# Order of work on VectorE and ScalarE in the expert loop of a diffusion layer

**Profile.** One profiled execution on the slowest core, in us unless ns is written; L12 is line 12 of the kernel. 1 busy time (PEld: TensorE's weight loads), 2 busy tenths in 40 slices (PEclk: granted clock), 3 DMA queues, 4 the chain that ended last, 5 costly groups with the idle time before them and its releaser, 6 DMA issues.

```text
span 3671.1 us, 58994 instructions
## 1 busy us (share of the span) xinstructions
PE 3492.4 (95%) x20872; PEld 3090.0 (84%) x20872; DVE 2836.4 (77%) x3738; ACT 1178.4 (32%) x1917; POOL 1152.9 (31%) x1002
## 2 busy tenths in 40 slices
PE   7999999999996999997899999999999999999996
PEld 3688888888885876467899999999999999999995
DVE  2566665666566225989799999999999999999997
ACT  1222322322332221119433333333333333333331
POOL 1444444444442523211222222222222222222231
PEclk9999999999998999999999999999999999999998
DMA  9444434434434423225999999999999999999995
GB/s 384 168 139 142 131 116 146 137 126 140 137 126 168 176 80 126 103 80 173 344 376 368 379 367 379 368 375 373 365 379 367 379 370 365 381 367 378 368 371 222
DMA packets 233659, 957.82 MB, mean 261 GB/s; under 512 B 23050, under 2 KB 64618, under 8 KB 158210
## 3 DMA queue, kind: packets, MB, share of 16 engines
q1 hardware_dynamic: 171730, 541.78, 39.9%
q0 software_dynamic: 55296, 402.68, 28.6%
q10 hardware_dynamic: 6576, 12.65, 1.1%
HBM read 918.06 MB, written 33.65 MB: 259 GB/s over the span
## 4 chain that ended last, share of the span: by engine, by line
DVEq 21%; DVE 18%; issue 6%; ACT 5%; PE 3%; ACTq 0%
DVEq L2179 20%; DVE Ub L2177 6%; DVE acc_r L2188 3%; ACT UH L1304 3%; DVE UL L1309 2%; DVE acc_x L2188 2%; DVE VL L1329 1%; DVE acc_d L2172 1%; DVE GB L2134 1%; ACT AHa L2072 1%; PE PS L2005 1%; PE PS L2006 1%; PE PS L2007 1%; ACT coef L2078 0%; ACT coef L2080 0%
## 5 line engine op out<-in xcount | busy, mean ns | idle before, releaser
L2006 PE MATMUL PS<-AL,VH 128*128 128x320 f32 x2048 | 637.6, 311 | 0.0
L1337 PE MATMUL PS<-xl,UH 128*128 128x320 f32 x2016 | 622.9, 309 | 0.0
L1338 PE MATMUL PS<-xh,UL 128*128 128x320 f32 x2016 | 622.9, 309 | 0.0
L1336 PE MATMUL PS<-xh,UH 128*128 128x320 f32 x2016 | 622.4, 309 | 0.0
L398 PE MATMUL PS<-hH,WH 128*128 128x512 f32 (+1 forms) x1312 | 479.0, 365 | 1.1 <-ACT mvT L667 1.0
L399 PE MATMUL PS<-hL,WH 128*128 128x512 f32 (+1 forms) x1312 | 461.1, 351 | 0.0
L400 PE MATMUL PS<-hH,WL 128*128 128x512 f32 (+1 forms) x1312 | 460.8, 351 | 0.0
L1958 POOL DMA_INDIRECT Vb<-peer_v,stage x192 | 212.0, 1104 | 753.0 <-DVE acc_r L2188 504.8
L1958 POOL DMA_INDIRECT Ub<-peer_u,stage x192 | 227.8, 1187 | 598.7 <-DVE Ub L2177 561.5
L2006 PEld LDWEIGHTS PS<-AL,VH 128*128 128x128 f32 x2048 | 387.8, 189 | 0.2 <-issue 0.2
L2005 PE MATMUL PS<-AHa,VH 128*128 128x320 f32 x1024 | 325.1, 317 | 64.0 <-DVE acc_d L2172 27.5
(11 more groups left out here) (344 smaller groups left out, 7174.4 us busy)
## 6 DMA issues: line engine op xcount, KB each, us to landing
VR<-peer_vt SPq DMA_DIRECT2D x256, 512.0 KB
UR<-peer_ut SPq DMA_DIRECT2D x126, 1024.0 KB
AW<-wada SPq DMA_DIRECT2D x128, 512.0 KB, 3.8
WR<-wseq SPq DMA_DIRECT2D x224, 256.0 KB, 2.6
wr<-wmod SPq DMA_DIRECT2D x32, 1024.0 KB, 10.2
gates_dram<-GS SPq DMA_DIRECT2D x10, 2048.0 KB, 8.9
GB<-gates_dram SPq DMA_DIRECT2D x31, 640.0 KB
oR<-wout SPq DMA_DIRECT2D x32, 512.0 KB, 3.3
```

The source lines that it names most:

```text
L1336: pe.matmul(dst, high[:, j % 2, k, :], xh[:, k, :], start=(k == 0), stop=False)
L1337: pe.matmul(dst, high[:, j % 2, k, :], xl[:, k, :], start=False, stop=False)
L1338: last = pe.matmul(dst, low[:, j % 2, k, :], xh[:, k, :], start=False, stop=(k == KT - 1))
L2006: pe.matmul(low, VH[:, slot, j, cols], AL[:, :, b, :], start=False, stop=False)
```

**Timings so far.**

| | us |
|---|---|
| median of 3 runs | 3674.06 |
| lowest and highest run | 3669.34, 3677.08 |
| span of the profiled execution | 3671.1 |
| PE busy | 3492.4 (95%) |
| DVE busy | 2836.4 (77%) |
| ACT busy | 1178.4 (32%) |
| POOL busy | 1152.9 (31%) |

**Task.**

```python
def peer_ffn(h, lp):
    ...
    def one_block(args):
        xb, eb, gb = args
        act = jnp.einsum('td,ted->te', xb, u_tab[eb]).astype(jnp.float32)
        act = jax.nn.gelu(act, approximate=False) * gb
        return jnp.einsum('te,ted->td', act.astype(xb.dtype), v_tab[eb])
```

**Patch.** Five edits in the expert loop. The drain behind each dot goes, and with it the semaphore `s_act`; a weighing on ScalarE waits for the dot's own semaphore, `s_udone`. ScalarE copies U block 1 ahead of weighing 0 and U block 3 ahead of weighing 3. VectorE does the first addition ahead of the first dot. The gating of the next turn is cut in two: the products go ahead of weighted row 4, and the low parts (`low_first`) stay behind the last addition. ScalarE's copy of the gated values then has a wait of its own for the outputs of the turn before (`s_po`).

```diff
                     def keep_high(s, i):
 
                         act.wait_ge(s_gm, 2 * s + i + 1)
+                        if not (isinstance(s, int) and s == 0):
+                            act.wait_ge(s_po, KT * s)
                         if i == 0:
...
                     def weigh_dot(s, i):
-                        act.wait_ge(s_act, ROWS * s + i + 1)
+                        act.wait_ge(s_udone, GROUP + ROWS * s + i + 1)
...
-                        v_high(act, s, 2); v_high(act, s, 3); weigh(0)
+                        v_high(act, s, 2); v_high(act, s, 3)
                         if more: u_high(act, s + 1, 1)
+                        weigh(0)
...
                             dense_gelu(act, s + 1, 0); dense_gelu(act, s + 1, 1)
+                            u_high(act, s + 1, 3)
                         weigh(3)
                         if more:
-                            u_high(act, s + 1, 3); v_high(act, s + 1, 0); v_high(act, s + 1, 1)
+                            v_high(act, s + 1, 0); v_high(act, s + 1, 1)
...
                         gated(s, 0, GROUP).then_inc(s_gm, 1)
                         gated(s, 2, 1).then_inc(s_gm, 1)
+
+                    def low_first(s):
                         dve.wait_ge(s_gh, 2 * s + 1)
                         low(0, GROUP).then_inc(s_m, 1)
                         dve.wait_ge(s_gh, 2 * s + 2)
...
                                                  accum_out=dots[:, i:i + 1]).then_inc(s_udone, 1)
-                        dve.drain().then_inc(s_act, 1)
...
-                        v_low(dve, s, 2); v_low(dve, s, 3); dot(0); adds(s, 0)
-                        if more: u_low(dve, s + 1, 1)
+                        v_low(dve, s, 2); v_low(dve, s, 3); adds(s, 0); dot(0)
+                        u_low(dve, s + 1, 1)
...
-                        if more: v_low(dve, s + 1, 1)
+                        v_low(dve, s + 1, 1)
+                        gate_first(s + 1)
                         row(4)
-                        adds(s, 3); gate_first(s + 1)
+                        adds(s, 3); low_first(s + 1)
                         dot(5)
                         gate_last(s + 1)
```

More of the change, by code:

```diff
@@ L1875, in program @@
         s_udone, s_vdone = sem("u_rows_used"), sem("v_rows_used")
-        s_act, s_dgelu = sem("dots_done"), sem("dots_weighted")
+        s_dgelu = sem("dots_weighted")
         s_gb, s_gm, s_gh = sem("gates_loaded"), sem("dots_gated"), sem("gated_high_parts")
@@ L2215, in turn @@
                             return
-                        v_low(dve, s, 2); v_low(dve, s, 3); dot(0); adds(s, 0)
-                        if more: u_low(dve, s + 1, 1)
+                        v_low(dve, s, 2); v_low(dve, s, 3); adds(s, 0); dot(0)
+                        u_low(dve, s + 1, 1)
                         row(0); v_low(dve, s, 4); dot(1); v_low(dve, s, 5); row(1); adds(s, 1)
-                        if more: u_low(dve, s + 1, 2)
+                        u_low(dve, s + 1, 2)
                         dot(2); v_low(dve, s, 6); row(2); v_low(dve, s, 7); dot(3); adds(s, 2)
-                        if more: u_low(dve, s + 1, 3)
+                        u_low(dve, s + 1, 3)
                         row(3)
-                        if more: v_low(dve, s + 1, 0)
+                        v_low(dve, s + 1, 0)
                         dot(4)
-                        if more: v_low(dve, s + 1, 1)
+                        v_low(dve, s + 1, 1)
+                        gate_first(s + 1)
                         row(4)
-                        adds(s, 3); gate_first(s + 1)
+                        adds(s, 3); low_first(s + 1)
                         dot(5)
@@ L2237, in _ @@
                             dve.drain().then_inc(s, 1)
-                    gate_first(0); gate_last(0)
+                    gate_first(0); low_first(0); gate_last(0)
                     turn(0, 0, 0, True, True)
```

**After the run.** The kernel now needs 1.8% less time.

The changed kernel takes 3612.64 us (median of four runs; 3608.20 to 3614.81) against 3675.57 us before (here also four runs; 3669.34 to 3678.60). The medians differ by 63 us, or 1.7%. The ratio of the two times, with its 95% interval, is 0.9824 (0.9811 to 0.9838).

What follows compares the result with a forecast made beforehand. TensorE, the fullest engine, was taken as the bound: its idle 1.42 us a turn over 31 turns gave 44 us, of which about 0.8, 36 us, was counted on for full DMA queues: 3638 us, range 3622 to 3666 us.

Steps and rivals of the forecast that it cites:

- VectorE stops setting the pace and TensorE should find its inputs ready: Expert loop: VectorE's idle time a turn falls from 3.5 us to about 1 us of need, so TensorE's waits end.
- The bound of 1.42 us a turn: Expert loop: the most the change can take is TensorE's idle time, 58.11 - 56.69 = 1.42 us a turn.
- The last two turns: End of the expert loop: not treated apart; the sum took 1.42 us for each of 31 turns, 44 us.
- The discount to 0.8 of the sum: Expert loop's transfers: they would need 381 GB/s, just above the 380 shown, so 36 us of 44 us was counted on.
- The feared way to a slower kernel: ScalarE's earlier copies of U blocks 1 and 3 wait for data, delaying weighings: 0.5 us more a turn, 3690 us; slower 0.06.
- TensorE's two stops: Expert loop: TensorE's idle time ends on VectorE, 26.8 us behind the addition into acc_d, 20.8 us behind the gating's low part.
- 0.21 us of idle time behind each of six dots: VectorE in the expert loop: idle time where a drain stood behind each dot, which the change takes away.

**Why the prediction was right in direction and too small.**

The forecast was 3638 us (3622 to 3666); measured were 3612.6 us. A turn is one of the 32 passes of the expert loop. Before the change VectorE's own chain of work and idle time, 58.1 us a turn, set the pace, and not TensorE. The change took two kinds of idle time out of that chain. One lay behind the drains. The other lay behind ScalarE's copies of U blocks, which stood after its weighings (the Gelu and gate that it applies to VectorE's dots). The kernel then ran against TensorE's own matmuls, 56.1 us a turn. With these two parts alone the kernel took 3615.5 us.

- **"VectorE stops setting the pace and TensorE should find its inputs ready": right.** From 1900 to 3500 us TensorE's waits fell from 43 us in 53 stops to 3.9 us in 3. The waits of VectorE for U copies fell from 41.8 to 24.0 us and those for the gated copy from 11.0 us to none.
- **The bound of 1.42 us a turn was too small; this is the step that failed first.** The forecast held that no more than TensorE's idle time could be won, and took it as 58.11 - 56.69 us, with matmul busy time for TensorE's work. The turn fell by 2.06 us. Matmuls start every 0.146 us but are shown as 0.31 us long, so each stop hides part of itself behind the modelled end of the last matmul, and the first one after a stop is followed only 0.25 us later. One stop in the kernel before (start, duration, instruction):

```profile
2636.85 0.31 PE L1337 MATMUL PS<-xl,UH 128*128 128x320 f32 x1
2637.00 0.31 PE L1338 MATMUL PS<-xh,UL 128*128 128x320 f32 x1
2638.09 0.42 PE L2005 MATMUL PS<-AHa,VH 128*128 128x320 f32 x1 [0.79 <-DVE AL L2138]
2638.34 0.31 PE L2006 MATMUL PS<-AL,VH 128*128 128x320 f32 x1
```

  The profile gives it 0.79 us. By starts it cost 2638.34 - 2637.00 - 2 x 0.146 = 1.05 us. Counted so, the stops from 2300 to 3100 us make 26.4 us, or 1.9 us a turn. The busy time of the weight loads, 56.16 us in the same stretch, would have given 58.11 - 56.16 = 1.95 us a turn and 60 us. The Trainium skill (Trainium Kernel Development and Optimization, Performance Expectations) warns of this: "matmul busy time (the `TensorMatrix` row) is a bad metric for how close a kernel is to roofline", and names the busy share of weight loads as a good one. By that rule, the trace agrees, with 1.95 against a measured 2.06 us.
- **The last two turns were counted like the others.** They hold seven gathered pairs in place of six. VectorE bounds them even after the change: they last 60.6 and 59.2 us, and it is busy for 58.4 us in each. There its own saving counts, 6.2 us and not 2 x 1.42 = 2.8.
- **The discount to 0.8 of the sum for full DMA queues was wrong.** The forecast feared that the transfers could not pass the 380 GB/s of a late stretch of the kernel before. That was not a ceiling: after the change the loop moves 386 GB/s for 1200 us, with a busy share of 0.96. Together: the forecast had 44 us less a discount of 9, which is 35. The larger stops add 29 x 0.64 = 19 us, the last turns 3 us and the discount 9 us, and 1 us was lost outside the turns. That makes the 65 us by which the profiled executions differ (3671.1 against 3606.5); the medians differ by 63.
- **The feared way to a slower kernel began, and cost nothing.** It was that ScalarE, copying U earlier, finds blocks not yet landed and holds up the weighings behind them. ScalarE does wait for blocks of U, 209.9 us in 55 waits from 1900 to 3500 us, against 1.3 us in 4 before. But after the change VectorE waits only 24.0 us for the copies, within the time that it has to spare beside TensorE: it is busy for 385 of 400 us.
- **Which parts paid.** Alone, dropping the drains brings 35 us (3639.8 against 3674.4), moving the copies 42 us (3631.9), splitting the gating 16 us (3657.9), and moving the addition costs 42 us (3716.8). Drains and copies together reach 3615.5 us, all parts but the addition 3614.3 us, the whole change 3612.6 us. The forecast gave the addition credit for one of TensorE's two stops (26.8 us in 28 turns). That misreads the wait: VectorE was the bound, so serving TensorE earlier within VectorE's turn shortens nothing, and here it took the work away that had covered VectorE's own wait for a copy (0.8 us, then 2.6 us). This misreading did not show in the total, because the copies and the drains alone were enough to reach TensorE's pace.
- **One reading was loose.** The forecast put 0.21 us of idle time behind each of six dots. It is 0.21 us behind three of them and 0.28 to 0.38 us behind the two ahead of an addition; behind the sixth, ahead of the gating, it is about 0.14 us. No term of its sum rests on this.

Whether TensorE's 56.1 us a turn includes something of the traffic beside it was not tried by a run of its own. Between stops its matmuls start 0.146 us apart at 372 GB/s before and at 386 GB/s after, so that difference in traffic does not change its pace.

**What to carry to other kernels.**

When two engines wait for each other in a loop, add up each engine's work and the idle time that its own order makes. The longer sum is the pace, and the waits of the other engine are only its slack. On the engine with the longer sum, let something useful lie between a result and the wait for what another engine makes of it. Moving that useful work away cost 42 us here while VectorE was the bound, and nothing that could be measured once TensorE was. Measure TensorE's idle time by the starts of its matmuls or by its weight loads, not by matmul busy time. Do not take an observed transfer rate for a ceiling unless something waits for it.

**What the runs showed of the hardware.**

- With a drain behind a dot of 2.29 us, the next VectorE instruction started 0.29 us after the dot's accumulator read when it was a low part of V, 0.37 to 0.47 us after it when it was an addition out of PSUM, and 0.22 us after it when it was a product of the gating. Without the drain the next instruction started together with the 0.08 us accumulator read (2600.91 us for both) where it had nothing to wait for.
- A stop of TensorE cost 0.26 us more than its idle time in the profile: 1.05 us for one shown as 0.79 us. About 0.16 us of it hides behind the shown end of the last matmul (0.31 us long, 0.146 us to the next start), and 0.10 us lies between the first two starts after the stop (0.25 us).
- One core held 386 GB/s for 1200 us at a DMA busy share of 0.96. From 2300 to 3100 us gathers by index took 54.5% of the DMA engines' time and the other loads 41.4%. At a share of 0.96 to 0.97 the core had moved 372 GB/s before, so the busy share did not tell how much room was left. The Trainium skill (HBM Reference, Specifications (TRN2)) states that a core streaming alone measures about 425 GB/s. No stretch of 400 us of the expert loop comes near that on average (389 GB/s at most), though slices of 20 us in the changed kernel reach 423.
